# One branch's gates projected in the second stage of a hybrid decoder kernel, and the scan's state summed once

### What is the reference?

```python
h = rmsnorm(x, norm_g[l])
proj = einsum('bsd,de->bse', h, w_in[l])   # 9992 columns, 4096 of them gate logits
o_sb  = stick_breaking_attention(...) * silu(sb_z)            # 8 heads of 64
o_dn  = rmsnorm(gated_delta_rule(...)) * silu(dn_z)           # 4 heads of 128, 32 chunks of 64
o_rt  = head_groupnorm(retention_chunkwise(...)) * silu(rt_z) # 4 heads
o_mem = memory_cross_attention(mem_q, mem, ...)               # 256 memory tokens
gates = sigmoid(gate_logits + b_gate[l])                      # 4 branches x 1024 columns
merged = sum over the branches of gates[i] * (o_i @ w_br_i)
x = x + merged @ w_out[l]
# the scan inside gated_delta_rule
v_new = u - w @ state
o     = (q * exp(g)) @ state + a_intra @ v_new
state = state * exp(g_last) + (k * exp(g_last - g))^T @ v_new
```

### Which lines change?

Four things change. The 32 products for the kept gates move from the first stage to the second; there VectorE copies the raw logits from PSUM (f32), they are stored, and in the third stage ScalarE applies the tanh in place after the load. In the scan VectorE sums the state once, in f32, and ScalarE casts it to the bf16 copy that the next step's matmul reads; before, VectorE summed it twice. In the stick-breaking attention the matmul with the running sum (negones) is a unit of its own that can go ahead of the one with trineg, and the running sum waits for it alone. Projections of the second stage are issued in quarters in place of halves, and lanes of that stage other than the attention's are put ahead of it while their work lags behind the attention's steps.

```diff
@@ -151,13 +151,13 @@
             self.at[out] = s + us + (0.24 if eng == "pe" else 0.07)
 
 
-def weave(P, lanes):
+def weave(P, lanes, rank=lambda k: k):
 
     live = []
-    for rank, g in enumerate(lanes):
+    for k, g in enumerate(lanes):
...
             s = max(P.start(eng, toks, e[2][3] if len(e[2]) > 3 else None), P.bank_at(room) if room else 0.0)
-            key = (s, e[0])
+            key = (s, rank(e[0]))
...
@@ -392,12 +392,10 @@
 
     def fill_jobs(l):
         for blk in range(8):
-            yield "z", blk, ("w_in", l, C_SBZ + blk * 128 if blk < 4 else C_RTZ + (blk - 4) * 128, 128)
-        for dc in range(8):
-            yield "g", dc, ("w_in", l, C_G + KEPT * D + dc * 128, 128)
+            yield blk, ("w_in", l, C_SBZ + blk * 128 if blk < 4 else C_RTZ + (blk - 4) * 128, 128)
 
     def fill_lane(D):
-        for what, i, src in fill_jobs(D["l"]):
+        for i, src in fill_jobs(D["l"]):
             w = None
             for tc in range(NT):
                 while len(D["fill"]) >= 1:
...
@@ -411,22 +409,22 @@
                     P.unit("pq", ws=[w], w=w, tc=tc, q=q, p=p)
                     P.est("pe", 0.45, [p["free"]], p["mm"] if q == 3 else None)
                 w["done"] = p["mm"]
-                D["fill"].append((what, i, tc, p))
+                D["fill"].append((i, tc, p))
             P.over(w)
 
     def fill_ev_lane(D):
         n = 0
-        for _ in range(64):
+        for _ in range(32):
             while not D["fill"]:
                 yield lambda: D["fill"]
-            what, i, tc, p = D["fill"][0]
+            i, tc, p = D["fill"][0]
             free = D["fst"].get(n - RING)
             yield ("act", [p["mm"], free], 0, "silu")
             D["fill"].pop(0)
-            u = P.unit("f_ev", l=D["l"], what=what, i=i, tc=tc, n=n, p=p, free=free)
+            u = P.unit("f_ev", i=i, tc=tc, n=n, p=p, free=free)
             u["t"] = read(p)
-            P.est("act", 0.6 if what == "z" else 0.69, [p["mm"], free], u["t"], "silu")
-            v = P.unit("f_st", what=what, i=i, tc=tc, n=n, t=u["t"])
+            P.est("act", 0.6, [p["mm"], free], u["t"], "silu")
+            v = P.unit("f_st", i=i, tc=tc, n=n, t=u["t"])
             v["st"] = D["fst"][n] = (f"f_st{n % RING}", P.t(f"f_st{n % RING}", 16))
             P.at[v["st"]] = P.at[u["t"]] + 4.0
             n += 1
...
             P.est("pe", 0.5, [B["vn"], ofree], B["o"])
             if n < 31:
                 yield ("dve", [B["kv"], B["S"]["Sd"] if B["S"] else None], 0)
-                B["Sb"], B["Sf"] = ("ps6", P.t("ps6")), ("ps6", P.t("ps6"))
+                B["Sf"] = ("ps6", P.t("ps6"))
                 B["Sd"] = po()
+                P.unit("s_S", B=B)
+                P.est("dve", 0.69, [B["kv"]], B["Sf"])
+                P.est("pool", 1.05, [B["Sf"]], B["Sd"])
+                yield ("act", [B["Sf"]], 0)
+                B["Sb"] = ac()
                 D["S"] = B
-                P.unit("s_S", B=B)
-                P.est("dve", 0.69, [B["kv"]], B["Sb"])
-                P.est("dve", 0.69, [B["Sb"]], B["Sf"])
-                P.est("pool", 1.05, [B["Sf"]], B["Sd"])
+                P.unit("s_Sb", B=B)
+                P.est("act", 0.63, [B["Sf"]], B["Sb"])
             if i % 2 == 1:
                 N = dict(l=l, bt=bt, pr=i // 2, o=B["o"], prev=D["ring"].get("N"), pp=D["ring"].get("NN"), par=bt % 2,
...
 
     def s_phase(l):
         ring["banks"] = (5, 6, 7)
-        X = dict(l=l, qkv={}, over={}, steps=[], z=[], ln=[], run={}, tri={}, w={}, av={}, ob=[], ms=[], q=[], f=[], zfree={}, rope={}, rv={}, kd={}, qc={}, scm={},
-                 kv={}, Sb={}, o={}, norms=[], robs=[], free={}, mq={}, mem=None, pn=[], pt={}, st=None)
-        weave(P, [sb_w_lane(X), sb_z_lane(X), sb_tri_lane(X), sb_e_lane(X), sb_run_lane(X), sb_av_lane(X), sb_ob_lane(X),
-                  ev_lane(X, X["q"]), sb_proj_lane(X), m_lane(X), m_tr_lane(X), ev_lane(X, X["f"]), r_proj_lane(X), r_lane(X), r_rob_lane(X), r_norm_lane(X)])
+        X = dict(l=l, qkv={}, over={}, steps=[], z=[], ln=[], run={}, tri={}, cy={}, w={}, av={}, ob=[], ms=[], q=[], f=[], sg=[], zfree={}, rope={}, rv={}, kd={}, qc={}, scm={},
+                 kv={}, Sb={}, o={}, made=0, norms=[], robs=[], free={}, mq={}, mem=None, pn=[], pt={}, st=None)
+        lanes = [sb_w_lane(X), sb_z_lane(X), sb_tri_lane(X), sb_cy_lane(X), sb_e_lane(X), sb_run_lane(X), sb_av_lane(X), sb_ob_lane(X),
+                  ev_lane(X, X["q"]), sb_proj_lane(X), m_lane(X), m_tr_lane(X), ev_lane(X, X["f"]), r_proj_lane(X), r_lane(X), r_rob_lane(X), r_norm_lane(X), sg_ev_lane(X), sg_lane(X)]
+        total = 1.75 * 56 + 1.6 * 16 + 1.5 * 16 + 0.8 * 16
+
+        def rank(k):
+            if k < len(lanes) - 9 or k >= len(lanes) - 2:
+                return k
+            made = 1.75 * X["made"] + 1.6 * len(X["pn"]) + 1.5 * len(X["norms"]) + 0.8 * len(X["robs"])
+            return k - 100 if made / total < len(X["w"]) / 160 / 0.93 else k
+
+        weave(P, lanes, rank)
         barrier()
+
+    def sg_lane(X):
+        for dc in range(8):
+            w = None
+            for tc in range(NT):
+                while len(X["sg"]) >= 1:
+                    yield lambda: len(X["sg"]) < 1
+                yield ("pe", [], 1)
+                w = w or P.weight(("w_in", X["l"], C_G + KEPT * D + dc * 128, 128))
+                p = product()
+                for q in range(4):
+                    if q:
+                        yield ("pe", [], 0)
+                    P.unit("pq", ws=[w], w=w, tc=tc, q=q, p=p)
+                    P.est("pe", 0.45, [p["free"]], p["mm"] if q == 3 else None)
+                w["done"] = p["mm"]
+                X["sg"].append((dc, tc, p))
+            P.over(w)
+
+    def sg_ev_lane(X):
+        st = {}
+        for n in range(32):
+            while not X["sg"]:
+                yield lambda: X["sg"]
+            dc, tc, p = X["sg"][0]
+            free = st.get(n - 2)
+            yield ("dve", [p["mm"], free], 0)
+            X["sg"].pop(0)
+            u = P.unit("sg_ev", n=n, p=p, free=free)
+            u["t"] = read(p)
+            P.est("dve", 0.69, [p["mm"], free], u["t"])
+            v = P.unit("sg_st", i=dc, tc=tc, n=n, t=u["t"])
+            v["st"] = st[n] = (f"g_st{n % 2}", P.t(f"g_st{n % 2}", 16))
+            P.at[v["st"]] = P.at[u["t"]] + 4.0
+        P.gates = [st[30], st[31]]
 
     def sb_order():
         n = 0
...
 
     def sb_tri_lane(X):
         for n in range(160):
-            while len(X["ln"]) <= n or (n and not X["steps"][n][1]["first"] and n - 1 not in X["run"]):
-                yield lambda: len(X["ln"]) > n and (n == 0 or X["steps"][n][1]["first"] or n - 1 in X["run"])
+            while len(X["ln"]) <= n or (n and not X["steps"][n][1]["first"] and n not in X["cy"]):
+                yield lambda: len(X["ln"]) > n and (n == 0 or X["steps"][n][1]["first"] or n in X["cy"])
             _, k, u = X["steps"][n]
-            u["carry"] = None if k["first"] else X["run"][n - 1]
-            u["c1"] = None if k["first"] else X["steps"][n - 1][1]["c0"]
-            yield ("pe", [u["ln"], u["carry"]], 0)
+            yield ("pe", [u["ln"]], 0)
             u["tri"] = X["tri"][n] = ("sb_tri", P.t("sb_tri"))
             P.unit("sb_tri", u=u)
-            P.est("pe", 0.08 + (512 - k["c0"]) / 512 * (0.43 if k["first"] else 0.86), [u["ln"], u["carry"]], u["tri"])
+            P.est("pe", 0.08 + (512 - k["c0"]) / 512 * 0.45, [u["ln"]], u["tri"])
+
+    def sb_cy_lane(X):
+        for n in range(160):
+            while len(X["steps"]) <= n or "e" not in X["steps"][n][2] or (n and not X["steps"][n][1]["first"] and n - 1 not in X["run"]):
+                yield lambda: len(X["steps"]) > n and "e" in X["steps"][n][2] and (n == 0 or X["steps"][n][1]["first"] or n - 1 in X["run"])
+            _, k, u = X["steps"][n]
+            if k["first"]:
+                continue
+            u["carry"] = X["run"][n - 1]
+            u["c1"] = X["steps"][n - 1][1]["c0"]
+            yield ("pe", [u["e"], u["carry"]], 0)
+            u["cy"] = X["cy"][n] = ("sb_cy", P.t("sb_cy"))
+            P.unit("sb_cy", u=u)
+            P.est("pe", 0.08 + (512 - u["c1"]) / 512 * 0.45, [u["e"], u["carry"]], u["cy"])
 
     def sb_run_lane(X):
         for n in range(160):
-            while n not in X["tri"]:
-                yield lambda: n in X["tri"]
+            while len(X["ln"]) <= n or not (X["steps"][n][1]["first"] or n in X["cy"]):
+                yield lambda: len(X["ln"]) > n and (X["steps"][n][1]["first"] or n in X["cy"])
             _, k, u = X["steps"][n]
             if k["last"]:
+                while n not in X["tri"]:
+                    yield lambda: n in X["tri"]
                 X["run"][n] = u["tri"]
                 continue
-            toks = [u["ln"], None if k["first"] else u["tri"]]
+            toks = [u["ln"], None if k["first"] else u["cy"]]
             yield ("dve", toks, 0)
             u["run"] = X["run"][n] = ("sb_run", P.t("sb_run"))
```

(155 more changed lines are left out.)

2 lines of the change are left out of this document (removed).

### What did one profiled run look like?

One profiled execution on the slowest core, in us unless ns is written; L12 is line 12 of the kernel. 1 busy time (PEld: TensorE's weight loads), 2 busy tenths in 40 slices (PEclk: granted clock), 3 DMA queues, 4 the chain that ended last, 5 costly groups with the idle time before them and its releaser, 6 DMA issues.

```text
span 2900.9 us, 56915 instructions; the slowest of 8 cores (2878.7 to 2900.9 us)
## 1 busy us (share of the span) xinstructions
PE 2501.6 (86%) x18960; PEld 1199.8 (41%) x18960; DVE 1633.7 (56%) x2583; ACT 1745.2 (60%) x2589; POOL 500.2 (17%) x781
## 2 busy tenths in 40 slices
PE   2887889798898976999978889898889978689997
PEld 0344444353344432444433444444343534234443
DVE  4789981146544442655568898603655444345555
ACT  3756664388878795222346667536988788922223
POOL 1535332000000000111025344300001000011100
PEclk8989999998999996999988789999999999789998
DMA  5733215710110003433366231264101100054424
GB/s 144 110 48 53 40 30 113 145 25 18 17 32 9 17 12 87 82 75 73 102 161 95 38 56 27 51 162 73 19 12 27 29 15 11 15 125 76 80 62 174
DMA packets 116175, 184.41 MB, mean 64 GB/s; under 512 B 14528, under 2 KB 41408, under 8 KB 115904
## 3 DMA queue, kind: packets, MB, share of 16 engines
q0 software_dynamic: 52656, 82.50, 19.3%
q1 hardware_dynamic: 63248, 98.27, 11.2%
HBM read 220.22 MB, written 42.34 MB: 91 GB/s over the span
## 4 chain that ended last, share of the span: by engine, by line
PE 58%; DVE 13%; issue 9%; ACT 9%; DMA 8%; POOL 1%; DVEq 1%; SPq 0%; ACTq 0%; POOLq 0%
PE ps L2557 19%; PE ps L2758 7%; PE ps L2567 4%; PE ps L2579 4%; PE ps L2600 4%; PE ps L2605 3%; DMA gs<-s_fst 3%; DVE s_dacc L2028 3%; PE ps L2587 3%; PE ps L2614 2%; PE ps L2767 2%; PE ps L2369 2%; ACT s_spb L1883 1%; ACT s_pe L1911 1%; ACT s_wv L1890 1%
## 5 line engine op out<-in xcount | busy, mean ns | idle before, releaser
L2557 PE MATMUL ps<-s_hT,s_wb 128*128 128x512 bf16 x2688 | 643.9, 381 | 8.6 <-ACTq L1586 6.4
L2557 PEld LDWEIGHTS ps<-s_hT,s_wb 128*128 128x128 bf16 x2688 | 254.0, 98 | 319.3 <-issue 35.2
L1967 ACT ACTIVATE s_sg<-ps,s_bgh 128x512 f32<-128x512 f32 x192 | 132.0, 687 | 417.7 <-PE ps L2557 415.0
L2175 DVE TENSOR_TENSOR s_run<-s_run,s_spb 128x1024 bf16<-128x1024 bf16 (+3 forms) x288 | 173.8, 603 | 331.1 <-PE ps L2605 247.8
L1890 ACT ACTIVATE s_wv<-ps 128x1024 bf16<-128x1024 f32 (+2 forms) x320 | 285.6, 895 | 101.9 <-PE ps L2605 95.8
L1876 ACT ACTIVATE s_ez<-ps 128x1024 f32<-128x1024 f32 (+2 forms) x320 | 285.5, 892 | 51.2 <-PE ps L2591 37.1
L1883 ACT ACTIVATE s_spb<-s_ez 128x1024 bf16<-128x1024 f32 (+2 forms) x320 | 297.3, 929 | 7.0
L1664 POOL DMA_DIRECT2D s_wb<-w_in x252 | 138.1, 550 | 785.2 <-PE ps L2557 305.4
L2369 PE MATMUL ps<-s_hT,s_wb 128*128 128x512 bf16 x1024 | 249.9, 397 | 23.9 <-DMA s_wb<-w_in 9.9
L2028 DVE SCALAR_TENSOR_TENSOR s_dacc<-s_dxin,s_dncw,s_dacc 128x512 f32<-128x512 f32 x288 | 238.1, 838 | 25.7 <-ACT s_dacc L1788 14.5
L2567 PE MATMUL ps<-s_hT,s_wb 128*128 128x512 bf16 x1024 | 244.8, 391 | 1.8 <-ACT s_dnrs L1869 1.7
(11 more groups left out here) (261 smaller groups left out, 3837.0 us busy)
## 6 DMA issues: line engine op xcount, KB each, us to landing
s_wb<-w_in POOLq DMA_DIRECT2D x252, 256.0 KB, 4.6
gs<-s_fst SPq DMA_DIRECT2D x64, 256.0 KB, 4.1
s_kg<-gs SPq DMA_DIRECT2D x64, 256.0 KB, 6.4
s_xt<-xT SPq DMA_DIRECT2D x4, 2048.0 KB, 12.8
s_oRT<-xT SPq DMA_DIRECT2D x4, 2048.0 KB, 9.2
zs<-s_fst SPq DMA_DIRECT2D x64, 128.0 KB, 2.2
s_fst<-zs SPq DMA_DIRECT2D x64, 128.0 KB, 2.2
s_wout<-w_out POOLq DMA_DIRECT2D x16, 256.0 KB, 6.5
```

The source lines that it names most:

```text
L2557: i = pe.matmul(ps[b][:, :], lhsT=wb(w)[:, k, :], rhs=hT[:, k, tsl(u)], start=(k == 0), stop=(k == 7))
```

### How fast was the old version?

| what | before |
|---|---|
| median of 3 runs | 2904.17 us (2903.3 to 2926.62) |
| the profiled execution: its time | 2902.5 us |
| its span on the slowest core (core 5) | 2900.9 us |
| busy share TensorE, VectorE, ScalarE, GpSimd | 86%, 56%, 60%, 17% |
| chain that ended last, by engine | TensorE 58%, VectorE 13%, issue 9%, ScalarE 9%, DMA 8% |
| first layer: first stage, second stage, third stage (about, us from the start) | 80 to 560, 560 to 1130, 1130 to 1455 |

### What was predicted before the run?

It took TensorE's lone tail of fill products to set the first stage's barrier. Per layer -60 - 5 + 20 = -45 us, for two layers -90: 2904 - 90 = 2814 us, 8 times in 10 between 2772 and 2862 us.

### Did it help?

Faster: a run takes 2.9% less time than it did.

The changed kernel took 2824.19, 2824.76 and 2828.52 us in its undisturbed executions, the kernel before a median of 2905.14 us. The ratio is 0.971, 95% interval 0.965 to 0.977: about 80 us faster. (Executions in which the cores of one die ran at a lower granted clock, three here, are left out, and in the run with the gates alone moved the stages are read from cores 4 to 7 for that reason; in the run with the scan's old update put back two values of the first layer, 377.0 and 382.4 us to the scan's end, are probably too long by it.)

A forecast was written before the change was run, and what follows sets the result against it.

The forecast's parts named there:

- The tail sets the barrier: First stage's end, TensorE alone on fill products: 256 of 448 fill matmuls (104.6 us) leave, saving 60 us per layer.
- The scan change: First stage's scan: 21 us of VectorE sums go, a ScalarE cast enters each step; together a gain of 5 us per layer.
- The second stage takes up two thirds of the 60 us: Second stage, TensorE idle 80 of 570 us: the new order absorbs about two thirds, the stage grows by 20 us.
- The third stage costs nothing: Third stage, filled by TensorE: 32 tanh on ScalarE there cost nothing.
- The other side: Rival: second stage grows by the whole 60 us, scan by 10 us, ending at 2924 us; no separate chance given.

### Why was the prediction right, and where it was off?

The main cause of the measured gain: the 32 gate products of each layer left a tail of the first stage in which VectorE was silent and TensorE alone set the pace. With the gate products moved and nothing else changed that tail fell from 98.3 to 42.2 us, 56.1 us per layer. They went to a second stage that still had 96 us of TensorE's time idle, and that stage, in its new order, grew by only 12.3 us. The whole is -39.4 us per layer, 80 of 2905 us.

**The tail sets the barrier; the moved products leave the span, 60 us per layer.** The mechanism was right, the size 4 us too high. The estimate took 256 of the 448 fill matmuls of 400 to 570 us at their mean cost, 104.6 / 448 = 233 ns. That stretch began ahead of the tail, where the granted clock was as low as 0.74 (400 to 420 us). In the tail, from 480 to 500 us, the clock was 1.00, and the fill matmuls there start 215.8 ns apart: 256 * 215.8 ns = 55.2 us, close to the 56.1 us measured. The Trainium skill ("TensorE: Matmul & The Clock Gate", section "Wait — 56ns, not 53.3ns?") gives 215.7 ns from start to start for such a matmul at the full clock; the trace agrees.

**The scan change (one VectorE sum per step less, a ScalarE cast more) gains 5 us per layer.** Wrong in its sign. With the old update alone put back the first stage was 4.2 us shorter per layer; the kernel took 2818 to 2824 us against 2824 to 2829 us, which is too close to decide by itself. VectorE was indeed relieved (its busy time in the first stage fell from 327.8 to 311.3 us), but the relief bought nothing: every scan step now passes through one more engine, and VectorE waited 16.9 us in place of 4.5 for the product that opens a step. The failed step is the one that counted relief of a full engine as time of the stage. VectorE was 98% busy in the 20 us that this was read from, but 86% from the stage's start to the scan's end (320.6 of 371.6 us). The scan ended 374 us into the stage with or without those sums, and 372 us in the kernel before.

**The second stage takes up two thirds of the 60 us and grows by 20.** Right in kind, 8 us too cautious: it grew by 12.3 us. The prediction named the three parts of the new order as the reason and didn't weigh them. Taken away one at a time they were worth 29.5 us (the carry matmul as a unit of its own), 10.7 (the rank that puts lagging lanes ahead of the attention) and 9.1 (projections in quarters) per layer. It had left the clock out: the granted clock of the stage rose from 0.90 to 0.95, and TensorE's busy time grew by 39 us for about 55 us of matmuls at the full clock. The traces show where the missing 16 us went: on average over the cores and both layers 74 us of TensorE's busy time in that stage fell at the lower of its two clock levels before, and 31 us after. The 43 us between the two are done at the full clock in half the time, about 21 us less, enough for the missing 16.

**The third stage costs nothing.** Right: 350.4 us before, 349.5 after.

**The other side: the second stage absorbs nothing.** It didn't happen with the change, but it was nearer than its place in the prediction suggests: with the carry unit alone taken back the stage was 41.8 us longer per layer than before, and the kernel ran at 0.995 of before. The scan, which was to grow by 10 us there, ended 2.7 us later.

The sum was -45 us per layer and the measured one -39.4: +3.9 for the tail's size, +9.2 for the scan and -7.7 for the second stage account for the difference of 5.6 us but for 0.2. The errors partly cancelled, so 2814 us came closer to 2825 than its terms did.

What stays open is what keeps fill work out of the scan when the cast is there. In every kernel with the cast 131 fill matmuls started ahead of the scan's end, in every kernel without it 137, so 6 more are left for the tail. The 6 matmuls (1.3 us at 215.8 ns each) and the granted clock in the tail, 0.93 in place of 0.97 with the old update put back, make up most of the 3.4 us by which the tail is longer. Ahead of it TensorE idled 6.2 us of the scan's last 40 with the cast and 4.0 with the old update. Open is also how much the carry unit is worth without the rank and the quarters.

### What carries over to other kernels?

Ask first where an engine works alone ahead of a barrier: fill work that is left over there costs its full length (56 us here), and moved into a stage with idle time of the same engine it costs a part of that. How small a part depends on the order in the receiving stage: an order that gains nothing there today (587.9 against 585.1 us) can be what makes the move pay (29.2 us of growth without it, 9.7 with it), so the two are to be tried together. An engine that is 98% busy in one window beside a recurrence is no proof that its throughput is the limit of the stage (here it was 86% over the whole stretch); taking 17 us of work off it by a detour over another engine brought the scan's end no nearer and cost the stage 4 us.

### What did the runs show of the hardware?

The clock paid part of the move: with more for TensorE to do in the second stage (idle 65 us in place of 96) the granted clock of that stage was 0.95 in place of 0.90, and the busy time spent at the lower clock level fell from 74 to 31 us.

A switch of ScalarE's function table cost no more than the load itself. The timeline of the changed kernel (start, duration, engine, line) in the scan's last steps:

```profile
440.74 0.60 ACT L2029 ACTIVATE s_zst<-ps 128x512 bf16<-128x512 f32 x1
441.36 1.28 ACT L1946 ACT_TABLE_LOAD   x1
...
442.65 0.69 ACT L1946 ACTIVATE s_dnrs<-ps,s_epsd 128x512 f32<-128x512 f32 x1
```

The load follows the silu by 0.02 us and the next function follows the load by 0.01 us, 1.31 us in all. The Trainium skill ("ScalarE: Activation LUTs", section "What ACT_TABLE_LOAD costs") has 1283 ns for the load, with which the trace agrees, and 1380 ns of drain on top of it, which this trace doesn't show; the measurement decides.
